# Another packing of expert rows into blocks: 64 fixed rows for experts 1 to 4, 32 for 0 and 5, and eleven sorted places

## The chip, the core and the metric

The kernel runs on one core of one Trainium2 chip. The time is device microseconds of one execution, and smaller is better. A profile is one execution taken by the hardware profiler: TensorE is PE (matmuls) and PEld (loads of the stationary weights into the array, which overlap matmuls), VectorE is DVE, ScalarE is ACT, GpSimd is POOL, SyncE is SP. SP issues nearly all transfers of weights.

## What is computed

Two layers over 512 tokens of width 1024: a state-space mixer in layer 0, sparse attention in layer 1, and behind each a mixture of experts, on which the change works. Each token picks one of four groups and two of the four experts in it, so 512 tokens make 1024 rows for 16 experts. Each expert is a gated pair of products up to 256 and one back down:

```python
g_val, g_idx = lax.top_k(g_prob, 1)
in_group = jnp.take_along_axis(e_logits, g_idx[:, :, None], axis=1)[:, 0]
e_val, e_idx = lax.top_k(in_group, MOE_TOPK)
expert_id = g_idx * MOE_EXPERTS_PER_GROUP + e_idx
...
hid = jax.nn.silu(jnp.einsum('td,edf->tef', t, w1)) * jnp.einsum('td,edf->tef', t, w3)
out = jnp.einsum('tef,efd->td', hid * combine[..., None].astype(hid.dtype), w2)
```

w1 and w3 are 1024 x 256 per expert, w2 is 256 x 1024, all float32: three pieces of 1 MiB.

## The kernel before

**Blocks.** The expert stage works through blocks of 128 rows: RUNS = 11 of them, and up to OVER = 14 more that run only when the others overflow. Which rows belong to which expert is fixed by tables (lines 60 to 71). FIRST_ROWS gives the first six experts a fixed number of rows: 32 for experts 0 to 3, 64 for 4 and 5. ITEM_ROWS lists thirteen sorted places behind them (256, 160, three of 32, two of 128, six of 64), and ITEM_RANK says which place goes to the expert with the how-manieth largest rest. The ranking is done on the chip, since the counts come from the router: VectorE counts and ranks (`moe`, lines 2216 on, with constants from `routing_constants`, lines 2160 to 2179), TensorE turns places into lists of tokens, POOL gathers the rows of each block from DRAM (`gather`, line 741).

**One block on TensorE** (`moe`, lines 1105 on). `turn_rows` transposes the gathered rows, `up` multiplies them with w1 and w3 (8 steps of 128 over the width, a result of 512 columns), `turn_hidden` transposes the gated result, `down` multiplies with w2 (2 x 2 steps). A block with rows of several experts issues each step once per expert, each with its own columns of the stationary operand and its own rows of the result (`SIDES`, `up_part`, `down`):

```python
for k in ks:
    for _, s, rows in sides(n):
        last = mm(bank[2 + par][rows, :], xgT[par][:, k, rows], w13[s][:, :, k, :], k, KD)
```

A float32 matmul shows in the trace as two passes. Blocks before: 0 holds four experts of 32 rows; 1 two of 64; 2, 3 and 4 one of 128; 5 four of 32; 6 and 7 one of 128; 8, 9 and 10 two of 64. The order on TensorE is `up(b)`, `turn_hidden(b-1)`, `turn_rows(b+1)`, `down(b-1)`; for the last block one step of `up` stands ahead of `down(9)` and the rest behind it.

**Weights.** Six slots hold an expert's three pieces each; RING says in which order loads use them. The first six loads (the fixed experts) go out ahead of the stage. Loads 6 and up are the sorted places, issued by SP in order (`moe_loads`): the up pieces of load j wait until the last block that used load j-6 has done its up products (`LAST_BLOCK`), and the down piece of a place follows behind the place that W2_AFTER names, when the down products of that block are done. SP works strictly in order, so one wait holds up all loads behind it.

Of the kernel before, what the change touches and what calls it, by code (L numbers as in the profile page):

```python
# [20 lines left out]
ALU = mybir.AluOpType  # L21
# [3 lines left out]
P = 128  # L25
# [31 lines left out]
NG, EG = 4, 4  # L57
NE = NG * EG
FH = 256
FIRST_ROWS = (32,) * 4 + (64,) * 2  # L60
ITEM_RANK = (0, 1, 10, 11, 12, 2, 3, 4, 5, 6, 7, 8, 9)
ITEM_ROWS = (256, 160) + (32,) * 3 + (128,) * 2 + (64,) * 6
FIRST, ITEMS = len(FIRST_ROWS), len(ITEM_ROWS)
LOADS = FIRST + ITEMS
LOAD_AT = tuple(sum((FIRST_ROWS + ITEM_ROWS)[:j]) for j in range(LOADS + 1))
FIRST_RUNS = LOAD_AT[FIRST] // P
RUNS = LOAD_AT[LOADS] // P
OVER = 14
NB = RUNS + OVER
W2_AFTER = (2, 4, 5, 5, 5, 6, 8, 10, 10, 12, 12, 12, 12)  # L70
RING = (0, 1, 2, 5, 3, 4)
SIDES = tuple(tuple((j, max(LOAD_AT[j] - b * P, 0), min(LOAD_AT[j + 1] - b * P, P)) for j in range(LOADS)
                    if LOAD_AT[j] < (b + 1) * P and LOAD_AT[j + 1] > b * P) for b in range(RUNS)
              ) + tuple(((LOADS + ob, 0, P),) for ob in range(OVER))
LAST_BLOCK = tuple(max(b for b in range(NB) if any(j == k for k, _, _ in SIDES[b])) for j in range(LOADS + OVER))
assert FIRST_ROWS == (32,) * 4 + (64,) * 2 and ITEM_RANK == (0, 1, 10, 11, 12, 2, 3, 4, 5, 6, 7, 8, 9)
assert LOAD_AT[FIRST] == FIRST_RUNS * P and LOAD_AT[LOADS] == RUNS * P and sorted(ITEM_RANK) == list(range(ITEMS))
NOT_FIRST = 4096.0
TO_BLOCK = 1.5 * 2 ** 30
assert NT == 4 and P == 128 and NOT_FIRST >= NB * P  # L80
# [42 lines left out]
def build(nc, t):  # L123
    with ExitStack() as ctx:
        def sb(name, shape, dt=F32):
            return ctx.enter_context(nc.sbuf_tensor(name, shape, dt))
# [46 lines left out]
        def cell(j):  # L173

            return RING[j % 6]

# [37 lines left out]
        iota = sb("iota", [P, P])  # L214
# [39 lines left out]
        slot = [wts[:, i * EXPERT_SLOT:(i + 1) * EXPERT_SLOT] for i in range(4)] + [work[:, 18944 - EXPERT_SLOT:]]  # L254
# [59 lines left out]
        less_first, first_at, first_end, keybase, item_rank = (mv(NE) for _ in range(5))  # L314
# [18 lines left out]
        looked = pickT.rearrange("p t r -> p (t r)").rearrange("p (a e n) -> p a e n", a=2, e=NE)  # L333
        perm_rows = pickT.rearrange("p t r -> p (t r)")[:, 0:ITEMS * NE].rearrange("p (n e) -> p n e", e=NE)
        late_pick = pickT.rearrange("p t r -> p (t r)")
        pick = [slot[1][:, c * 512:(c + 1) * 512] for c in range(2)]
        low_w2 = work[:, 18944 - EXPERT_SLOT - 2 * D:18944 - EXPERT_SLOT]
        assert mv.at <= 18944 - EXPERT_SLOT - 2 * D, mv.at

# [73 lines left out]
        def filled(eng, filling, ob):  # L413

            return eng.If(ob < filling)
# [16 lines left out]
        def _(sp):  # L432
# [44 lines left out]
            def load_up(l, e, s, i):  # L477
                src = t[("moe_w1", "moe_w3")[i]][l].rearrange("e (p k) f -> e p k f", k=KD)[bass.DynSlice(e, 1)].rearrange("o p k f -> (o p) k f")
                sp.dma_start(w13[s][:, i], src).then_inc(sem(f"exp13_{s}.{l}"), 16)

            def load_expert(l, e, s):
                for i in range(2):
                    load_up(l, e, s, i)
# [6 lines left out]
            def load_w2(l, e, s):  # L490
                src = t["moe_w2"][l].rearrange("e (p k) n -> e p k n", k=2)[bass.DynSlice(e, 1)].rearrange("o p k n -> (o p) k n")
                sp.dma_start(w2s[s], src).then_inc(sem(f"exp2_{s}.{l}"), 16)
# [20 lines left out]
            load_ada(11, ada[0], sem("ada_in"))  # L513
            sp.wait_ge(sem("d_late"), 2)
            load_wo(7)
            load_expert(0, 2, 2)
            load_w2(0, 2, 2)
            for e in range(2):
                sp.wait_ge(sem("pe_wo"), 3 + e)
                load_expert(0, e, e)  # L520
                load_w2(0, e, e)

            def moe_loads(l):
                if l == 0:
                    load_up(0, 3, 5, 1)
                    load_w2(0, 3, 5)
                    store_rows(0, 0)
                    store_rows(0, 1)
                    sp.wait_ge(sem("pe_wo"), CT // 2 - 2 + NT)
                    load_up(0, 3, 5, 0)  # L530
                    load_w2(0, 4, 3)
                    store_rows(0, 2)
                    store_rows(0, 3)
                    sp.wait_ge(sem("xn_stored.0"), count("xn_stored.0", 16 * NT))
                    sp.wait_ge(sem("pe_rt.0"), count("pe_rt.0", 1))
                    load_expert(0, 4, 3)
                    sp.wait_ge(sem("n_tr.1"), count("n_tr.1", KD))
                    load_expert(0, 5, 4)
                    load_w2(0, 5, 4)
                else:  # L540
                    sp.wait_ge(sem("pe_pv"), 8)
                    load_up(1, 3, 5, 0)
                    for tt in range(3):
                        store_rows(1, tt)
                    sp.wait_ge(sem("pe_xo"), 2 * NT)
                    load_expert(1, 2, 2)
                    load_up(1, 3, 5, 1)
                    load_w2(1, 2, 2)
                    store_rows(1, 3)
                    load_w2(1, 3, 5)  # L550
                    load_w2(1, 4, 3)
                    sp.wait_ge(sem("xn_stored.1"), count("xn_stored.1", 16 * NT))
                    sp.wait_ge(sem("n_tr.3"), count("n_tr.3", KD))
                    sp.wait_ge(sem("gath1_0"), 16)
                    load_expert(1, 5, 4)
                    load_w2(1, 5, 4)
                sp.wait_ge(sem(f"over_ids.{l}"), count(f"over_ids.{l}", 1))

                def item_w2(e, j):

                    sp.wait_ge(sem(f"pe_o.{l}"), count(f"pe_o.{l}", LAST_BLOCK[j - 6] + 1))
                    load_w2(l, e, cell(j))

                for j in range(FIRST, LOADS):
                    e = sp.value_load(permi[0:1, j - FIRST:j - FIRST + 1], min_val=0, max_val=NE - 1)
                    sp.wait_ge(sem(f"pe_h.{l}"), count(f"pe_h.{l}", LAST_BLOCK[j - 6] + 1))
                    load_expert(l, e, cell(j))
                    for n in range(ITEMS):
                        if W2_AFTER[n] == j - FIRST:
                            e = sp.value_load(permi[0:1, n:n + 1], min_val=0, max_val=NE - 1)  # L570
                            item_w2(e, FIRST + n)

                filling = overflow(sp, l)
                sp.wait_ge(sem(f"a_pick.{l}"), count(f"a_pick.{l}", 1))
                for ob in range(OVER):
                    with filled(sp, filling, ob):
                        e = sp.value_load(ovi[0:1, ob:ob + 1], min_val=0, max_val=NE - 1)
                        j = LOADS + ob
                        sp.wait_ge(sem(f"pe_h.{l}"), count(f"pe_h.{l}", LAST_BLOCK[j - 6] + 1))
                        load_expert(l, e, cell(j))  # L580
                        item_w2(e, j)
# [22 lines left out]
                             ).then_inc(sem("wo_dsa_in"), 16)  # L604
            sp.wait_ge(sem("pe_qkv"), NT + 2)
            for e in range(2):
                load_expert(1, e, e)
                load_w2(1, e, e)
            load_expert(1, 4, 3)
            moe_loads(1)  # L610
            for i in range(NT):
                sp.wait_ge(sem("x_up.4"), count("x_up.4", i + 1))
# [7 lines left out]
        def _(pool):  # L620
# [33 lines left out]
            def item_places():  # L654

                rest = [0] * (NE - ITEMS)
                steps(item_table[:, 0], list(LOAD_AT[FIRST:LOADS]) + rest)
                steps(item_table[:, 1], list(ITEM_ROWS) + rest)
                pool.drain()
# [1191 lines left out]
        def _(dve):  # L1851
# [308 lines left out]
            def routing_constants():  # L2160

                dve.memset(less_first, 0.0)
                dve.memset(first_at, 0.0)
                dve.drain()
                dve.memset(less_first[:, 0:4], -32.0)
                dve.memset(less_first[:, 4:6], -64.0)
                dve.tensor_scalar(first_at[:, 0:4], iota[:, 0:4], 32.0, None, ALU.mult)
                dve.tensor_scalar(first_at[:, 4:6], iota[:, 0:2], 64.0, float(P), ALU.mult, ALU.add)
                dve.tensor_copy(item_rank[:, 0:2], iota[:, 0:2])
                dve.tensor_copy(item_rank[:, 2:5], iota[:, 10:13])  # L2170
                dve.tensor_copy(item_rank[:, 5:13], iota[:, 2:10])
                dve.tensor_copy(item_rank[:, 13:], iota[:, 13:NE])
                dve.drain()
                dve.tensor_scalar(row_base[:, 0], bc(less_first, NT), 1.0 / P, None, ALU.mult)
                dve.tensor_scalar(row_base[:, 1], bc(first_at, NT), 1.0 / P, None, ALU.mult)
                dve.tensor_tensor(first_end, first_at, less_first, ALU.subtract)
                stt(keybase, less_first, float(NE), iota[:, 0:NE], ALU.mult, ALU.subtract)
                dve.tensor_scalar(same_expert, rep(pref[:], NE), float(NT), None, ALU.is_lt)
                dve.memset(base2[:, 0:1], float(RUNS * P))
                dve.drain()  # L2180
# [470 lines left out]
```

## Time and profile before

| what | us |
|---|---|
| median of 3 runs | 1241.75 (1241.37 to 1243.92) |
| the profiled execution | 1239.62 |
| its span, first to last instruction | 1237.9 |
| expert stage of layer 0, first gather to last block | about 589 to 742 |
| expert stage of layer 1 | about 1062 to 1216 |
| TensorE busy in the span | 1156.8 (93%) |

The summary gives busy time per engine and, for the chain of work that ended last, shares by engine. A list of waits names who waited for whom. A table by stage gives busy time per engine, granted clock and DMA share in chosen stretches. The timeline merges like instructions that follow each other; what stands in brackets is the idle time of the engine ahead of the row and what ended it.

### The profile page before, as it was taken

Reading aid. Unit: us, or ns where it says so; the run is one execution under the profiler, and the core shown is the slowest. Engines: PE = TensorE matmul, PEld = TensorE weight load, DVE = VectorE, ACT = ScalarE, POOL = GpSimd, SP = SyncE. Lnnn points to the kernel's source line nnn. Section 1 sums busy time; section 2 is a strip of 40 time slices with the busy share of each in tenths; the row PEclk is TensorE's granted clock in tenths of the full one; section 3 lists DMA queues with packets and bytes.
Section 4 is the critical chain, followed back from the end, with each engine's and each line's share of the span. In section 5 each row is a group of like instructions: output and inputs, shape, how many; then the busy total and the mean of one; then the engine's idle time right before and its main releaser. Section 6 shows DMA issues by size and latency. Waiting matters only on the chain.

```text
span 1237.9 us, 15413 instructions
## 1 busy us (share of the span) xinstructions
PE 1156.8 (93%) x4959; PEld 619.4 (50%) x4959; DVE 665.7 (54%) x1474; ACT 361.7 (29%) x913; POOL 183.9 (15%) x285
## 2 busy tenths in 40 slices
PE   4999999999999999998899979999889999899977
PEld 3565666656666555445344424443554444444422
DVE  2368677676776754437643317138875434743224
ACT  2134444444444422002112114112254542012210
POOL 1012232322323223000100021101110000100002
PEclk9999999999999999999999989999999999999988
DMA  9940985527255172478599969100191004799985
GB/s 324 360 136 19 331 271 196 198 75 262 89 191 211 63 294 113 164 317 341 218 420 422 420 266 326 39 0 1 32 312 65 1 1 163 267 419 422 420 343 200
DMA packets 99549, 269.57 MB, mean 218 GB/s; under 512 B 17517, under 2 KB 50589, under 8 KB 84752
## 3 DMA queue, kind: packets, MB, share of 16 engines
q1 hardware_dynamic: 81088, 233.07, 50.3%
q10 hardware_dynamic: 12912, 19.43, 4.8%
q0 software_dynamic: 5472, 16.14, 3.7%
q8 instruction: 37, 0.61, 0.2%
q14 instruction: 40, 0.33, 0.1%
HBM read 255.56 MB, written 24.71 MB: 226 GB/s over the span
## 4 chain that ended last, share of the span: by engine, by line
PE 64%; issue 12%; DVE 9%; DMA 7%; DVEq 3%; ACT 2%; POOL 1%; SPq 1%; POOLq 0%; ACTq 0%
PE bank L784 51%; DMA wts<-in_moe_w 5%; PE bank L959 2%; DVE work L1866 2%; DMA work<-in_ada_w 1%; PE bank L1263 1%; DVE wts L1866 1%; POOL work L774 1%; PE bank L1150 1%; PE bank L1398 1%; PE bank L1385 1%; DVE work L1855 1%; PE bank L967 1%; DVEq L1881 1%; ACT work L1473 1%
## 5 line engine op out<-in xcount | busy, mean ns | idle before, releaser
L784 PE MATMUL bank<-wts 128*128 128x512 f32 (+1 forms) x1312 | 456.3, 500 | 0.7 <-DVE work L1866 0.5
L784 PE MATMUL bank<-wts,work 128*128 128x512 f32 (+2 forms) x1088 | 381.3, 599 | 8.0 <-DVEq L2341 4.7
L784 PEld LDWEIGHTS bank<-wts 128*128 128x128 f32 x1312 | 244.4, 190 | 176.0 <-issue 159.9
L784 PEld LDWEIGHTS bank<-wts,work 128*128 128x128 f32 (+2 forms) x1088 | 141.2, 158 | 183.3 <-issue 170.9
L784 PE MATMUL bank<-work 128*64 128x512 f32 (+4 forms) x368 | 132.0, 551 | 15.8 <-DMA wts<-in_moe_w 10.3
L1473 ACT ACTIVATE work<-bank 128x512 f32<-128x512 f32 (+2 forms) x123 | 65.1, 547 | 189.3 <-PE bank L784 114.2
L1866 DVE SCALAR_TENSOR_TENSOR work<-work 128x512 f32<-128x512 f32 (+5 forms) x125 | 94.6, 758 | 27.5 <-ACT work L1770 19.2
L1866 DVE SCALAR_TENSOR_TENSOR work<-work,bank 128x256 f32<-128x256 f32 x54 | 22.6, 419 | 127.3 <-ACT work L1697 106.3
L1866 DVE SCALAR_TENSOR_TENSOR wts<-wts,cond 128x1024 f32<-128x1024 f32 x68 | 87.9, 1292 | 4.1
L784 PEld LDWEIGHTS bank<-work 128*64 128x64 f32 (+2 forms) x368 | 42.7, 148 | 61.8 <-issue 52.1
L1697 ACT ACTIVATE work<-bank 128x256 f32<-128x256 f32 x22 | 8.5, 384 | 212.3 <-PE bank L784 212.3
L741 POOL DMA_INDIRECT work<-xn_rows,work x22 | 22.2, 1010 | 211.3 <-PE bank L1150 149.6
L705 POOL TENSOR_TENSOR work<-work 128x256 f32<-128x256 f32 x32 | 27.8, 868 | 170.1 <-DVE work L2109 126.6
L2358 DVE TENSOR_TENSOR work<-bank,work 128x512 f32<-128x512 f32 x22 | 15.2, 692 | 66.2 <-PE bank L784 66.0
L666 POOL TENSOR_TENSOR rstd<-ssq,expo 128x1 f32<-128x1 f32 x16 | 10.4, 653 | 254.3 <-ACT ssq L1483 254.3
L1688 ACT ACTIVATE work<-bank,modcol,acol 128x128 f32<-128x128 f32 x88 | 33.1, 457 | 49.7 <-PE bank L1150 49.7
L784 PE MATMUL bank<-xn,work 128*64 128x512 f32 (+1 forms) x96 | 42.6, 594 | 2.8 <-DMA wts<-in_moe_w 2.8
L1607 ACT ACTIVATE work<-work 128x128 f32<-128x128 f32 x128 | 40.4, 387 | 1.2 <-DMA work<-running_sums 1.2
L1479 ACT ACTIVATE xn<-x_res 128x1024 f32<-128x1024 f32 x16 | 16.8, 1051 | 81.6 <-DVE x_res L2158 65.2
L1817 ACT ACTIVATE xn<-xn,work 128x128 f32<-128x128 f32 (+3 forms) x64 | 35.1, 550 | 19.1 <-DVE work L2573 19.1
L1629 ACT ACTIVATE work<-work 128x256 f32<-128x256 f32 x32 | 13.3, 417 | 90.0 <-POOL work L707 90.0
L2569 DVE CUSTOM_DVE_ANT_0 xn<-bank,work 128x128 f32<-128x128 f32 (+3 forms) x64 | 27.6, 487 | 22.0 <-PE bank L1398 18.0
(267 smaller groups left out, 1313.4 us busy)
## 6 DMA issues: line engine op xcount, KB each, us to landing
wts<-in_moe_w SPq DMA_DIRECT2D x78, 1024.0 KB, 19.0
wts<-in_ada_w SPq DMA_DIRECT2D x10, 4096.0 KB, 13.4
work<-in_moe_w SPq DMA_DIRECT2D x24, 1024.0 KB, 23.5
wts<-in_ssd_w_in SPq DMA_DIRECT2D x15, 1024.0 KB, 10.5
xn<-in_moe_w SPq DMA_DIRECT2D x12, 1024.0 KB, 23.7
slot_rows<-work ACTq DMA_DIRECT2D x20, 512.0 KB, 8.1
wts<-in_ssd_w_in SPq DMA_DIRECT2D x16, 512.0 KB, 12.0
work<-running_sums ACTq DMA_DIRECT2D x32, 256.0 KB, 3.7
```

Source lines behind the costliest of these rows:

```text
L705: pool.tensor_tensor(yb, yb, skip, ALU.add)
L741: pool.indirect_dma_start(xg[b % 2], None, xn_dram[l], bass.IndirectOffsetOnAxis(ap=idx[:, b:b + 1], axis=0), bounds_check=SEQ - 1, oob_is ...
L784: return pe.matmul(out, lhsT, rhs, start=(k == 0), stop=(k == n - 1))
L959: last = pe.matmul(bank[6][:, h * HD:(h + 1) * HD], wmat[:, h, :], xdt[:, h * HD:(h + 1) * HD], start=True, stop=True)
L1473: return act.activation(out, in_, ACT.Copy)
L1479: act.activation(xn[:, tt], x[:, tt], ACT.Square, accum_out=ssq[:, i, tt:tt + 1])
L1607: act.activation(sums[j % 2][:, h, :], sums[j % 2][:, h, :], ACT.Relu, bias=gacs[par][:, j, h:h + 1], scale=-1.0)
L1688: act.activation(xgT[par][:, 4 + k, :], bank[1][:, k * P:(k + 1) * P], ACT.Identity, bias=modcol[:, 3 * i, 4 + k:5 + k], scale=acol[:, i, ...
L1817: act.activation(Sm[u % 2][:, i, 0:w], Sm[u % 2][:, i, 0:w], ACT.Exp, bias=nmx[:, kv, i:i + 1], accum_out=rsum[:, tt % 2, 4 * kv + i:4 * k ...
L1866: return dve.scalar_tensor_tensor(out=out, in0=a, scalar=s, in1=b, op0=op0, op1=op1)
L2358: dve.tensor_tensor(yo[par][:, 0:512], bank[6][:], gatebc[:, 0:512], ALU.mult)
L2569: dve.tensor_tensor_reduce(out=Sm[u % 2][:, i, 0:w], in0=bank[i][:, 0:w], in1=sel[:, tt, 0:w], scale=HD ** -0.5, scalar=-3e38, op0=ALU.add ...
```

## The change

Experts 1 to 4 get 64 fixed rows, experts 0 and 5 get 32, and FIRST_EXPERT holds the order in which they are laid out and loaded. Eleven sorted places are left: 64, 256, 160, 32, 64, 128, 128 and four of 64; the two lowest ranks of before lose theirs. All rows together stay 1408, so RUNS stays 11. W2_AFTER, RING, the slot that holds a scratch matrix (`pick`) and the constants of the routing follow.

```diff
-FIRST_ROWS = (32,) * 4 + (64,) * 2
-ITEM_RANK = (0, 1, 10, 11, 12, 2, 3, 4, 5, 6, 7, 8, 9)
-ITEM_ROWS = (256, 160) + (32,) * 3 + (128,) * 2 + (64,) * 6
+FIRST_ROWS = (64,) * 4 + (32,) * 2
+FIRST_EXPERT = (1, 2, 3, 4, 0, 5)
+ITEM_RANK = (4, 0, 1, 10, 5, 2, 3, 6, 7, 8, 9)
+ITEM_ROWS = (64, 256, 160, 32, 64) + (128,) * 2 + (64,) * 4
...
-W2_AFTER = (2, 4, 5, 5, 5, 6, 8, 10, 10, 12, 12, 12, 12)
-RING = (0, 1, 2, 5, 3, 4)
+W2_AFTER = (2, 2, 4, 5, 5, 6, 8, 10, 10, 10, 10)
+RING = (0, 1, 5, 2, 3, 4)
...
-        pick = [slot[1][:, c * 512:(c + 1) * 512] for c in range(2)]
+        pick = [slot[0][:, c * 512:(c + 1) * 512] for c in range(2)]
...
-                load_expert(0, e, e)
-                load_w2(0, e, e)
+                load_expert(0, FIRST_EXPERT[e], e)
+                load_w2(0, FIRST_EXPERT[e], e)
...
-                dve.memset(less_first[:, 0:4], -32.0)
-                dve.memset(less_first[:, 4:6], -64.0)
-                dve.tensor_scalar(first_at[:, 0:4], iota[:, 0:4], 32.0, None, ALU.mult)
-                dve.tensor_scalar(first_at[:, 4:6], iota[:, 0:2], 64.0, float(P), ALU.mult, ALU.add)
-                dve.tensor_copy(item_rank[:, 0:2], iota[:, 0:2])
-                dve.tensor_copy(item_rank[:, 2:5], iota[:, 10:13])
-                dve.tensor_copy(item_rank[:, 5:13], iota[:, 2:10])
-                dve.tensor_copy(item_rank[:, 13:], iota[:, 13:NE])
+                dve.memset(less_first[:, 0:6], -32.0)
+                dve.memset(first_at[:, 0:1], float(LOAD_AT[4]))
+                dve.memset(first_at[:, 5:6], float(LOAD_AT[5]))
+                dve.drain()
+                dve.memset(less_first[:, 1:5], -64.0)
+                dve.tensor_scalar(first_at[:, 1:5], iota[:, 0:4], 64.0, None, ALU.mult)
+                dve.tensor_copy(item_rank[:, 0:1], iota[:, 4:5])
+                dve.tensor_copy(item_rank[:, 1:3], iota[:, 0:2])
+                dve.tensor_copy(item_rank[:, 3:4], iota[:, 10:11])
+                dve.tensor_copy(item_rank[:, 4:5], iota[:, 5:6])
+                dve.tensor_copy(item_rank[:, 5:7], iota[:, 2:4])
+                dve.tensor_copy(item_rank[:, 7:11], iota[:, 6:10])
+                dve.tensor_copy(item_rank[:, 11:], iota[:, 11:NE])
```

The other loads of fixed experts change in the same way as the one shown. The new blocks: 0 holds experts 1 and 2, 1 holds 3 and 4 (two of 64 each); 2 holds experts 0 and 5 with 32 rows each and place 0 with 64; 3 and 4 place 1; 5 place 2; 6 the last 32 rows of place 2, place 3 with 32 and place 4 with 64; 7 and 8 one of 128; 9 and 10 two of 64.

TensorE, layer 0, the up products of block 2 and what follows (bank2 receives them; wts, xn and work are the buffers in which the slots lie). Before, one expert:

```order
L784 MATMUL bank7<-wts,work 32x512 x3
L784 MATMUL bank7<-work 32x512
L784 MATMUL bank2<-wts,work 128x512 x8
L1186 MATMUL bank4<-ident,work 128x128 x2
L1150 MATMUL bank0<-ident,work 128x128 x4
```

And now, three experts, of which the last of eight steps is shown, and what follows it:

```order
L786 MATMUL bank2<-wts,work 32x512
L786 MATMUL bank2<-xn,work 32x512
L786 MATMUL bank2<-wts,work 64x512
L1188 MATMUL bank4<-ident,work 128x128 x2
L1152 MATMUL bank0<-ident,work 128x128 x4
```

The eight matmuls with 128 rows became 24, and in each step two with 32 rows of the result are followed by one with 64. Block 6 reads the same, with other slots.

TensorE, layer 0, the down products of the block that held four experts (block 5; bank6 and bank7 receive the two halves). Before:

```order
L784 MATMUL bank6<-wts,work 32x512 x2
L784 MATMUL bank6<-work 32x512
L784 MATMUL bank6<-wts,work 32x512 x3
L784 MATMUL bank6<-work 32x512
L784 MATMUL bank6<-wts,work 32x512
L784 MATMUL bank7<-wts,work 32x512 x2
```

And now the down products of block 6:

```order
L786 MATMUL bank6<-work 32x512
L786 MATMUL bank6<-wts,work 32x512
L786 MATMUL bank6<-wts,work 64x512
L786 MATMUL bank7<-work 32x512
L786 MATMUL bank7<-wts,work 32x512
L786 MATMUL bank7<-wts,work 64x512
```

Each step of four matmuls with 32 rows became one of three matmuls with two sizes.

## Rows read from the trace of the kernel before

**Rows 1.** The page: busy time by engine, and the last chain's shares.

```profile
PE 1156.8 (93%) x4959; PEld 619.4 (50%) x4959; DVE 665.7 (54%) x1474; ACT 361.7 (29%) x913; POOL 183.9 (15%) x285
PE 64%; issue 12%; DVE 9%; DMA 7%; DVEq 3%; ACT 2%; POOL 1%; SPq 1%; POOLq 0%; ACTq 0%
```

**Rows 2.** List of waits: engine, line, awaited; us in total, times, longest.

```profile
PE bank L784 <- DMA wts<-in_moe_w: 13.1, 4, 5.4
```

**Rows 3.** Table by stage: stretch, its length, busy us by engine, clock, DMA share.

```profile
653.00:664.00 11.00, 11.00 (x78) 3.78 (x77) 3.10 (x8) 1.64 (x5) 0.99 (x1) 1.00 1.02 425
711.00:735.00 24.00, 17.39 (x78) 6.54 (x77) 4.70 (x10) 2.76 (x7) 0.54 (x1) 0.86 0.67 278
```

**Rows 4.** DMA view of 600 to 735 us, in 40 slices, and by queue.

```profile
GB/s 0 0 170 425 416 424 426 419 399 433 418 419 426 427 409 425 425 416 421 430 414 416 428 420 414 421 433 408 424 431 415 420 420 430 425 416 346 165 0 155
DMA packets 8362, 49.71 MB, mean 368 GB/s; under 512 B 1239, under 2 KB 1239, under 8 KB 3360
...
q1 hardware_dynamic: 5616, 40.90, 72.5%
```

**Rows 5.** TensorE's timeline, layer 0, last block: start, us, line, operation, idle ahead.

```profile
718.00 0.61 PE L784 MATMUL bank<-xn,work 128*64 128x512 f32 x1 [1.66 <-DMA wts<-in_moe_w]
718.01 0.64 PE L784 MATMUL bank<-wts,work 128*64 128x512 f32 x1
...
724.03 1.09 PE L784 MATMUL bank<-work 128*64 128x512 f32 x1 [4.95 <-DMA wts<-in_moe_w]
...
728.11 0.59 PE L784 MATMUL bank<-work 128*64 128x512 f32 x1
```

**Rows 6.** TensorE's timeline, layer 1, last block.

```profile
1191.70 0.61 PE L784 MATMUL bank<-xn,work 128*64 128x512 f32 x1 [1.13 <-DMA wts<-in_moe_w]
...
1198.17 1.09 PE L784 MATMUL bank<-work 128*64 128x512 f32 x1 [5.39 <-DMA wts<-in_moe_w]
...
1202.40 0.59 PE L784 MATMUL bank<-work 128*64 128x512 f32 x1
```

**Rows 7.** VectorE's timeline, layer 0, routing constants and first routing operation.

```profile
575.38 0.07 DVE L2162 MEMSET work<- 128x16 f32 x1
...
576.73 0.06 DVE L2179 MEMSET work<- 128x1 f32 x1
576.87 0.24 DVE L1855 TENSOR_TENSOR work<-bank,rstd 128x80 f32<-128x80 f32 x1
```

**Rows 8.** TensorE's timeline, layer 0, blocks 2 to 8.

```profile
641.77 10.47 PE L784 MATMUL bank<-wts,work 128*128 128x512 f32 x24
...
668.40 7.03 PE L784 MATMUL bank<-xn,work 128*128 128x512 f32 x16
...
691.68 7.09 PE L784 MATMUL bank<-wts,work 128*64 128x512 f32 x32
```

**Rows 9.** TensorE's timeline, layer 0, block 0 with four experts.

```profile
598.13 0.63 PE L784 MATMUL bank<-wts,work 128*32 128x512 f32 x3
598.15 0.62 PE L784 MATMUL bank<-work 128*32 128x512 f32 x1
598.55 0.63 PE L784 MATMUL bank<-wts,work 128*32 128x512 f32 x3
```

**Rows 10.** Timeline of matmuls and weight loads (PEld), layer 0, between widths.

```profile
640.22 0.20 PEld L1186 LDWEIGHTS bank<-ident,work 128*128 128x128 f32 x1 [0.24 <-issue]
...
640.65 0.39 PE L1186 MATMUL bank<-ident,work 128*128 128x128 f32 x2
...
656.72 0.11 PEld L784 LDWEIGHTS bank<-wts,work 128*32 128x32 f32 x2 [0.76 <-issue]
...
616.49 0.59 PE L784 MATMUL bank<-xn,work 128*64 128x512 f32 x1
617.01 0.31 PEld L1186 LDWEIGHTS bank<-ident,work 128*128 128x128 f32 x2 [0.81 <-issue]
```

**Rows 11.** The page: the gathers of rows, with count.

```profile
L741 POOL DMA_INDIRECT work<-xn_rows,work x22 | 22.2, 1010 | 211.3 <-PE bank L1150 149.6
```

More of the change, by code:

```diff
@@ L75 @@
 LAST_BLOCK = tuple(max(b for b in range(NB) if any(j == k for k, _, _ in SIDES[b])) for j in range(LOADS + OVER))
-assert FIRST_ROWS == (32,) * 4 + (64,) * 2 and ITEM_RANK == (0, 1, 10, 11, 12, 2, 3, 4, 5, 6, 7, 8, 9)
-assert LOAD_AT[FIRST] == FIRST_RUNS * P and LOAD_AT[LOADS] == RUNS * P and sorted(ITEM_RANK) == list(range(ITEMS))
+assert FIRST_ROWS == (64,) * 4 + (32,) * 2 and FIRST_EXPERT == (1, 2, 3, 4, 0, 5)
+assert ITEM_RANK == (4, 0, 1, 10, 5, 2, 3, 6, 7, 8, 9)
+assert LOAD_AT[LOADS] == RUNS * P and sorted(ITEM_RANK) == list(range(ITEMS))
 NOT_FIRST = 4096.0
@@ L515, in _ @@
             load_wo(7)
-            load_expert(0, 2, 2)
-            load_w2(0, 2, 2)
+            load_expert(0, FIRST_EXPERT[3], 2)
+            load_w2(0, FIRST_EXPERT[3], 2)
             for e in range(2):
                 sp.wait_ge(sem("pe_wo"), 3 + e)
-                load_expert(0, e, e)
-                load_w2(0, e, e)
+                load_expert(0, FIRST_EXPERT[e], e)
+                load_w2(0, FIRST_EXPERT[e], e)
             def moe_loads(l):
                 if l == 0:
-                    load_up(0, 3, 5, 1)
-                    load_w2(0, 3, 5)
+                    load_up(0, FIRST_EXPERT[2], 5, 1)
+                    load_w2(0, FIRST_EXPERT[2], 5)
                     store_rows(0, 0)
@@ L529, in moe_loads @@
                     sp.wait_ge(sem("pe_wo"), CT // 2 - 2 + NT)
-                    load_up(0, 3, 5, 0)
-                    load_w2(0, 4, 3)
+                    load_up(0, FIRST_EXPERT[2], 5, 0)
+                    load_w2(0, FIRST_EXPERT[4], 3)
                     store_rows(0, 2)
@@ L535, in moe_loads @@
                     sp.wait_ge(sem("pe_rt.0"), count("pe_rt.0", 1))
-                    load_expert(0, 4, 3)
+                    load_expert(0, FIRST_EXPERT[4], 3)
                     sp.wait_ge(sem("n_tr.1"), count("n_tr.1", KD))
-                    load_expert(0, 5, 4)
-                    load_w2(0, 5, 4)
+                    load_expert(0, FIRST_EXPERT[5], 4)
+                    load_w2(0, FIRST_EXPERT[5], 4)
                 else:
                     sp.wait_ge(sem("pe_pv"), 8)
-                    load_up(1, 3, 5, 0)
+                    load_up(1, FIRST_EXPERT[2], 5, 0)
                     for tt in range(3):
@@ L545, in moe_loads @@
                     sp.wait_ge(sem("pe_xo"), 2 * NT)
-                    load_expert(1, 2, 2)
-                    load_up(1, 3, 5, 1)
-                    load_w2(1, 2, 2)
+                    load_expert(1, FIRST_EXPERT[3], 2)
+                    load_up(1, FIRST_EXPERT[2], 5, 1)
+                    load_w2(1, FIRST_EXPERT[3], 2)
                     store_rows(1, 3)
-                    load_w2(1, 3, 5)
-                    load_w2(1, 4, 3)
+                    load_w2(1, FIRST_EXPERT[2], 5)
+                    load_w2(1, FIRST_EXPERT[4], 3)
                     sp.wait_ge(sem("xn_stored.1"), count("xn_stored.1", 16 * NT))
@@ L554, in moe_loads @@
                     sp.wait_ge(sem("gath1_0"), 16)
-                    load_expert(1, 5, 4)
-                    load_w2(1, 5, 4)
+                    load_expert(1, FIRST_EXPERT[5], 4)
+                    load_w2(1, FIRST_EXPERT[5], 4)
                 sp.wait_ge(sem(f"over_ids.{l}"), count(f"over_ids.{l}", 1))
@@ L606, in _ @@
             for e in range(2):
-                load_expert(1, e, e)
-                load_w2(1, e, e)
-            load_expert(1, 4, 3)
+                load_expert(1, FIRST_EXPERT[e], e)
+                load_w2(1, FIRST_EXPERT[e], e)
+            load_expert(1, FIRST_EXPERT[4], 3)
             moe_loads(1)
```

## The prediction

> **What bounds the kernel now.** I read the summary first. TensorE is busy 93% of the span, and of the chain that ended last 64% is TensorE and 7% DMA [rows 1], so a change counts if it alters the time of TensorE's stream or one of the waits that interrupt it. Next come the waits: TensorE's matmuls wait for expert weights four times, 13.1 us in all [rows 2]. The table by stage places them. In the middle of each expert stage TensorE is busy for the whole of a window (11.00 of 11 us), while at its end, in layer 0, the stretch 711 to 735 holds only 17.39 us of work in 24, at a mean clock of 0.86 [rows 3]. In the middle, then, matmuls set the pace; at the end, weights do.
>
> Why weights at the end: in the window 600 to 735 the DMA engines run at 399 to 433 GB/s in every slice but the first three and the last four, 49.71 MB, of which the queue with the weights brings 40.90 MB, that is 13 sorted places of three 1 MiB pieces [rows 4]. The stage's transfers are as long as the stage.
>
> The timeline shows the price of each wait. Layer 0: the last block begins after a wait of 1.66 us, the second-last block's down products after 4.95 us more, and after that five rounds of matmuls take 4.08 us (724.03 to 728.11) instead of 5 x 0.43 = 2.15, at the lower clock, so 1.9 us more [rows 5]. Layer 1: 1.13 and 5.39 us, and 4.23 us for five rounds (1198.17 to 1202.40), so 2.1 us more [rows 6]. Together 13.1 + 4.0 = 17.1 us.
>
> **Part 1: two sorted places fewer per layer.** The row total stays 1408, eleven blocks, so no block goes. What goes is 2 x 3 x 1.05 MB = 6.3 MB of weights per layer. At 420 GB/s the 49.71 MB become 43.4 MB and take 103 us instead of 118: about 15 us of slack where 6.6 us of waiting stood. What is late next? I followed the new issue order with a price of 3 us per piece (1.05 MB at the weights' part of the rate, 420 x 40.90 / 49.71 = 345 GB/s [rows 4], since gathers and stores run beside them). The gates on SP's queue are now: places 0 and 1 after block 0's up products, 2 and 3 after block 1's, 4 to 6 after block 2's, 7 after block 4's, 8 to 10 after block 6's. The last three start at about 675, where block 6's up products end (668.40 and 7.03 us) [rows 8], and bring six up pieces by about 698; block 10 wants its own at 716.3, where the wait of 1.66 us ahead of 718.00 begins [rows 5]. The four down pieces of places 7 to 10 wait for block 6's down products, which end ahead of the matmuls of 691.68 [rows 8]; those of block 9 land by about 704, against 716. All others lead by more. So the wait goes to nothing, and TensorE is the next to be late. I take the full -17.1 us; the least is -13.1, if the slow rounds stay although the idle time ahead of them goes.
>
> Initial loads keep number, slots and sizes: only which expert lies where changes. Block 0 now needs two of them, block 1 the next two, block 2 the last two, each one block later than before or at the same one, so no wait comes in there. POOL fills its table at the kernel's start under the first layer's scan; nothing waits for that.
>
> **Part 2: constants on VectorE.** Four instructions come into the routing constants, and one pipeline drain. They stand directly ahead of the routing: the last constant starts at 576.73 and the first routing operation at 576.87 with no idle time, and block 0 waits for the routing. The sixteen constants in all start between 575.38 and 576.73, 0.09 us each with their two drains [rows 7]; five more are 0.45 us per layer, +0.9 us in all, and nothing hides it. Two lists that shrink from 13 to 11 lie beside block 0's gather and are worth nothing.
>
> **Part 3: two blocks of 32, 32 and 64 rows.** This decides the sign. Blocks with one expert cost 24 passes of a 512-column matmul (16 up, 8 down), 10.47 us, 0.43 us each [rows 8]. A block with four 32-row experts has four times as many, but takes no longer: four of them, one per group of 32 columns of the array, start within 0.02 us (598.13 and 598.15), and the next four come 0.42 us later [rows 9]. Two of 64 columns share in the same way [rows 5]. So experts of one block are free as long as they share a round. All blocks before hold experts of one width: 32, 64 or 128 columns. Nowhere does the trace show two widths within a round, and the change makes two blocks per layer in which each step goes 32, 32, 64.
>
> What does the trace show when widths follow each other? Between matmuls of one width the next weights are loaded while the last matmul still runs: the weight side pauses 0.24 us, even where the program passes to another kind of work behind a semaphore (640.22, the transposes of the hidden rows, loaded ahead of their first matmul at 640.65) [rows 10]. When the width changes, no load runs ahead: TensorE's weight side sits idle 0.76 us going from 128 to 32 columns at 656.72, and 0.81 us going from 64 back to 128 at 617.01; and there the next work starts 0.52 us after the last round's start at 616.49, instead of 0.43 [rows 10]. No semaphore explains this: "issue" means that the profile shows no wait. I read it as: a new width begins only when the array has emptied. In these rows old and new width also lie on the same columns, so they can't separate "the width is another" from "the columns are taken"; but with one width columns being taken does not stop a weight load from running ahead, and that makes me choose the first.
>
> The Trainium skill, "TensorEngine Tiling (Array Packing)", section "Tiling Modes", states this as a rule: tiles of one mode work in parallel, and changing the mode, not just the tile, drains the engine. It speaks against this change. By that rule the sum of this section is a loss of some 34 us; read without it, as a matter of columns alone, it is a gain of 16 us.
>
> The price if a change of width empties the array: a step's two 32-column experts run their two passes side by side, then the 64-column expert its two. That is 2 x 0.43 = 0.86 us more per step; 8 up and 4 down steps make 10.3 us per mixed block. Within them the width changes 15 + 7 = 22 times (entry and exit are paid before too: six blocks per layer are narrow before and after), at 0.52 - 0.43 = 0.09 us each, 2.0 us. So 12.3 us per mixed block, and two blocks in two layers: +49.2 us. All of it lies on the path, since TensorE is busy throughout these windows [rows 3]. Bounds: nothing, if the three share a round (less than nothing is excluded, as a round can't be shorter than one pass); and, above, if a change costs a whole matmul and load (0.59 + 0.11 - 0.43 = 0.27 us [rows 10]), 88 x 0.18 = 15.8 us more, +65.0.
>
> **Sum.** Profiled execution 1239.6 us, span 1237.9: 1239.6 - 17.1 + 0.9 + 49.2 = 1272.6. That execution lies 2.1 us under the median of the runs (1241.75), so I put the forecast at 1275 us.
>
> **Rivals.**
> (a) Faster: the three experts share a round. The place is the mixed block's step; the price of part 3 becomes zero, and it decides as long as the extra is under 4 us per mixed block (16.2 / 4). 1239.6 - 17.1 + 0.9 = 1223.4, as a run about 1225. For it: 32-column groups visibly run independently of each other [rows 9], and the 64 columns of the third expert are groups that the other two don't touch. The Trainium skill, "TensorE: Matmul & The Clock Gate", Part 3, describes the array as 32x32 sub-arrays chosen by masks that work at once, which favours this rival; no row has two widths side by side to agree or disagree. Against it: the idle weight loads at each change of width.
> (b) Half: one of the two passes overlaps, say because the wide expert's first pass follows the narrow ones' first at once. +25 instead of +49: 1248.4, as a run about 1250. Nothing in the rows points to it.
> (c) The change doesn't do what it says: eleven places don't hold the rows and an extra block runs. The trace has 22 gathers, eleven per layer [rows 11], so none runs now. Routed as the reference routes these inputs, layer 1's expert 5 has 63 rows for 64 places (32 fixed and a place of 32), and every other expert fits as well; the kernel would have to route two rows otherwise. It would add a block of 10.5 us [rows 8] and three pieces of 3 us that nothing hides: 1275 + 19.5 = 1294.5.
>
> **How the numbers follow.** Part 3 as forecast 0.66, (a) 0.25, (b) 0.06, (c) 0.03. A measurement can tell about 0.2%, 2.5 us, from no change. (a) is faster by 1.3%; the forecast, (b) and (c) are slower by over 0.2%; 0.02 goes to no change, for a mixture in between, out of (b). So faster 0.25, same 0.02, slower 0.73. The forecast's own range is 1267 (a change of width costs nothing beyond the lost overlap, -7.9) to 1290 (nearly the whole +15.8). Since (a) alone holds more than 0.2, the range reaches down to it: 1222 to 1290.
>
> **What would show it.** In the changed kernel's timeline, blocks 2 and 6 of each layer: 24 rounds at 0.43 us with three starts within 0.03 us (rival (a)), or 32-column and 64-column matmuls taking turns every 0.96 us, 1.92 us per step, with the weight side idle before each turn (forecast; up products of 15 instead of 7 us, down products of 7.5 instead of 3.5). No wait for expert weights in TensorE's list of waits, and no slow clock at block 10, in either case: if a wait for weights remains, part 1 is wrong. The weights' queue in the expert stage falls by 6.3 MB. The forecast fails if the first reading shows, since nothing else in the change costs more than a microsecond.

## The result, and the profile after

| | us, median | runs | ratio to the kernel before, 95% interval |
|---|---|---|---|
| before | 1241.74 | 4 (1241.37 to 1243.92) | |
| after | 1277.34 | 4 (1275.32 to 1281.11) | 1.0286 [1.0259, 1.0313] |

The changed kernel is slower by 35.6 us. Its profiled execution took 1276.79 us with a span of 1275.0, that is 37.1 more than the span before. The page of the changed kernel, against [rows 1]:

```profile
PE 1209.1 (95%) x4863; PEld 625.9 (49%) x4863; DVE 665.5 (52%) x1482; ACT 362.0 (28%) x913; POOL 184.1 (14%) x287
...
PE 80%; DVE 8%; DVEq 3%; DMA 3%; ACT 2%; issue 2%; SPq 0%; ACTq 0%; POOLq 0%
...
L786 PE MATMUL bank<-wts 128*128 128x512 f32 (+1 forms) x1312 | 457.6, 501 | 2.1 <-DMA wts<-in_dsa_w_in 1.6
...
L743 POOL DMA_INDIRECT work<-xn_rows,work x22 | 22.2, 1009 | 256.4 <-PE bank L1152 194.1
```

TensorE issues 96 matmul passes fewer and is busy 52.3 us longer. The gathers are still 22, as in [rows 11]: no extra block ran. One small wait is longer: 1.6 us for the sparse attention's first weights (`in_dsa_w_in`), behind layer 0's experts, which took 0.20 in the trace of before.

Where the time is added: the timeline of TensorE and its weight loads in block 2 of layer 0. One step, and the start of the next, against the one-expert blocks of [rows 8] and the weight side of [rows 10]:

```profile
623.45 0.62 PE L786 MATMUL bank<-xn,work 128*32 128x512 f32 x1
623.47 0.11 PEld L786 LDWEIGHTS bank<-wts,work 128*32 128x32 f32 x1
623.47 0.11 PEld L786 LDWEIGHTS bank<-xn,work 128*32 128x32 f32 x1
623.89 0.59 PE L786 MATMUL bank<-wts,work 128*32 128x512 f32 x1
623.90 0.59 PE L786 MATMUL bank<-xn,work 128*32 128x512 f32 x1
624.42 0.19 PEld L786 LDWEIGHTS bank<-wts,work 128*64 128x64 f32 x2 [0.84 <-issue]
624.42 1.62 PE L786 MATMUL bank<-wts,work 128*64 128x512 f32 x3
625.42 0.11 PEld L786 LDWEIGHTS bank<-wts,work 128*32 128x32 f32 x1 [0.81 <-issue]
625.43 0.11 PEld L786 LDWEIGHTS bank<-xn,work 128*32 128x32 f32 x1
625.43 0.62 PE L786 MATMUL bank<-xn,work 128*32 128x512 f32 x1
```

The two narrow experts run their two passes together (0.45 us from the first to the second). Then the weight side stands idle for 0.84 us, and the wide expert's weights go in only when its own first matmul starts (both at 624.42), 0.52 us after the second narrow pass. The row at 624.42 merges three records: the wide expert's two passes, and one narrow one of the next step. A window of the same timeline that opens behind the first wide pass shows the second by itself:

```profile
624.90 0.59 PE L786 MATMUL bank<-wts,work 128*64 128x512 f32 x1
```

It starts 0.48 us after the first. The next step's narrow weights go in at 625.42, 0.52 us after that, with the weight side idle for 0.81 us again. One step thus takes 0.45 + 0.52 + 0.48 + 0.52, about 1.98 us, where a one-expert block takes two passes of 0.43; all steps of the mixed blocks have these four intervals within 0.01 us. The eight up steps of block 2 last from 623.45 to 639.32, where the transposes behind them begin: 15.87 us, against 7.03 for a block with one expert [rows 8], or 15.87 / 8 = 1.984 per step. So the twelve steps of a mixed block cost 12 x (1.984 - 0.86) = 13.5 us more. The four down steps come at the same pace:

```profile
654.41 0.62 PE L786 MATMUL bank<-work 128*32 128x512 f32 x1
...
656.39 0.62 PE L786 MATMUL bank<-work 128*32 128x512 f32 x1
...
658.38 0.62 PE L786 MATMUL bank<-work 128*32 128x512 f32 x1
```

Where time went away: no wait of TensorE for `in_moe_w` is left in the whole list of waits, where [rows 2] had 13.1 us. The table by stage of the changed kernel, against [rows 3], with the stretch 735 to 745 added in which the last block now begins (columns: stretch, length, then busy us on PE, PEld, DVE, ACT, POOL, granted clock, DMA share, GB/s):

```profile
711.00:735.00 24.00, 24.00 (x84) 9.07 (x85) 8.69 (x24) 4.33 (x12) 0.99 (x1) 1.00 0.98 407
735.00:745.00 10.00, 10.00 (x46) 4.55 (x42) 4.36 (x11) 2.28 (x6) 0.00 (x0) 1.00 0.02 9
```

The last block of layer 0 in the timeline, against [rows 5]:

```profile
744.05 1.08 PE L786 MATMUL bank<-wts,work 128*64 128x512 f32 x4
745.71 0.64 PE L786 MATMUL bank<-wts,work 128*64 128x512 f32 x1 [0.58 <-ACT work L1475]
...
746.18 0.59 PE L786 MATMUL bank<-wts,work 128*64 128x512 f32 x1
```

TensorE is busy up to 745 and at the full clock (2.4 GHz, 1.00); the one idle time shown behind that, 0.58 us, ends with ScalarE and not with a transfer. The rounds that took 0.82 us in the mean at the lower clock are back at 0.43 to 0.47. The transfers have slack now. DMA view of 600 to 745 us in 40 slices, against [rows 4]:

```profile
GB/s 5 0 66 424 421 433 419 381 409 427 371 278 419 363 432 418 249 290 393 425 422 431 182 194 0 0 0 45 416 390 394 428 424 425 418 434 314 118 0 0
DMA packets 7209, 42.25 MB, mean 291 GB/s; under 512 B 1137, under 2 KB 1137, under 8 KB 2976
...
q1 hardware_dynamic: 4752, 34.61, 58.8%
```

The weights' queue brings 34.61 MB, that is 33 pieces instead of 39, and there are slices of 0 GB/s in mid-stage: transfers wait for slots, that is for TensorE, no longer the other way round (SP waits up to 30.3 us for TensorE's matmuls ahead of an up piece in this stage).

### The profile page after: what moved, and what is told of

The parts are those of the page before. It is cut to its first block, busy times and chain, and to the rows that moved or that the text cites. A ratio compares the mean times of both kernels' runs of the same rounds, so it can differ in the third digit from the quotient of the medians.

```text
span 1275.0 us, 15173 instructions
## 1 busy us (share of the span) xinstructions
PE 1209.1 (95%) x4863; PEld 625.9 (49%) x4863; DVE 665.5 (52%) x1482; ACT 362.0 (28%) x913; POOL 184.1 (14%) x287
## 4 chain that ended last, share of the span: by engine, by line
PE 80%; DVE 8%; DVEq 3%; DMA 3%; ACT 2%; issue 2%; SPq 0%; ACTq 0%; POOLq 0%
PE bank L786 67%; PE bank L961 2%; DMA work<-in_ada_w 1%; PE bank L1152 1%; DVE work L1868 1%; DVE wts L1868 1%; DMA wts<-in_dsa_w_in 1%; PE bank L1400 1%; PE bank L1387 1%; PE bank L1292 1%; PE bank L833 1%; DVE work L1857 1%; ACT work L1475 1%; PE bank L969 1%; DVEq L1883 1%
## 5 line engine op out<-in xcount | busy, mean ns | idle before, releaser
L786 PE MATMUL bank<-wts,work 128*128 128x512 f32 (+2 forms) x992 | 411.2, 601 | 6.1 <-DVE work L1939 2.4
L786 PEld LDWEIGHTS bank<-wts,work 128*128 128x128 f32 (+2 forms) x992 | 136.6, 162 | 217.6 <-issue 205.9
L786 PE MATMUL bank<-work 128*64 128x512 f32 (+4 forms) x400 | 148.2, 549 | 7.5 <-DVEq L2348 3.3
L786 PEld LDWEIGHTS bank<-work 128*64 128x64 f32 (+2 forms) x400 | 49.2, 159 | 72.6 <-issue 60.2
L961 PEld LDWEIGHTS bank<-work 128*128 128x128 f32 x256 | 32.5, 191 | 4.5 <-DVE work L2097 3.2
## 6 DMA issues: line engine op xcount, KB each, us to landing
wts<-in_ada_w SPq DMA_DIRECT2D x10, 4096.0 KB, 13.5
xn<-in_moe_w SPq DMA_DIRECT2D x8, 1024.0 KB, 10.3
```

Source lines behind the costliest of these rows:

```text
L786: return pe.matmul(out, lhsT, rhs, start=(k == 0), stop=(k == n - 1))
L961: last = pe.matmul(bank[6][:, h * HD:(h + 1) * HD], wmat[:, h, :], xdt[:, h * HD:(h + 1) * HD], start=True, stop=True)
```

## Experiments

Theory: in a block with two widths each change of width lets the array run empty, so nothing overlaps across it. Rivals: a third expert (its weights, its small matmuls) costs by itself; or another part of the change does.

**The wide expert in two halves.** The edit to the changed kernel's `up_part` and `down`, which run over `tiles(n)` where they ran over `sides(n)`:

```diff
+                def tiles(n):
+                    wide = len(SIDES[n]) == 3
+                    return [(j, s, slice(lo, lo + 32)) for j, s, rows in sides(n)
+                            for lo in range(rows.start, rows.stop, 32)] if wide else sides(n)
```

> The changed kernel, but in blocks 2 and 6 of each layer the expert with 64 rows is issued as two matmuls of 32 rows with the same weights, so that each step has four matmuls of one width. Theory (a change of width empties the array): the four share a round, a step takes 0.86 us instead of 1.985, 12 steps in 4 blocks give back 4 x 13.5 = 54 us of the changed kernel's 1277: about 1223, faster than both kernels. Rival (what costs is three sets of weights in a block, or more small matmuls): no gain, 1277 or above.

Measured: 1224.96 us, ratio to before 0.986 [0.984, 0.9879]. With the same weights and results and 96 passes more, it is 52.4 us faster than the changed kernel, and faster than both kernels. Its timeline, block 2 of layer 0:

```profile
624.11 0.62 PE L786 MATMUL bank<-xn,work 128*32 128x512 f32 x1
624.12 1.03 PE L786 MATMUL bank<-wts,work 128*32 128x512 f32 x3
624.57 0.59 PE L786 MATMUL bank<-xn,work 128*32 128x512 f32 x1
624.57 1.01 PE L786 MATMUL bank<-wts,work 128*32 128x512 f32 x3
625.00 0.59 PE L786 MATMUL bank<-xn,work 128*32 128x512 f32 x1
625.00 1.01 PE L786 MATMUL bank<-wts,work 128*32 128x512 f32 x3
```

A new round starts every 0.43 us (624.57, 625.00), four tiles in each, as in the four-expert block of [rows 9]. Three experts do share a round when all tiles have one width.

**One expert fewer.** Two tiles of 64 in the mixed blocks; one narrow expert is left out:

```diff
+                def tiles(n):
+                    got = sides(n)
+                    if len(got) == 3:
+                        got = [(got[0][0], got[0][1], slice(0, 64)), got[2]]
+                    return got
```

> The changed kernel, but blocks 2 and 6 of each layer leave one of the experts with 32 rows out: its rows are multiplied with the other one's weights, as one matmul with 64 rows beside the third expert's 64. All loads and waits stay. Theory (the cost is the mixture of widths): nothing of part 3 is left, about 1223, the same as with the 64 rows split in two. Rival (weights of a third expert cost something of their own, on the queue or in the array): this one is faster than the split one by that cost.

Measured: 1225.34 us (ratio to before 0.9865 [0.9844, 0.9886]), the same as the split kernel within 0.4 us. A third set of weights costs nothing on TensorE that can be measured; its transfers stay in both kernels.

**The same matmuls, grouped by width.**

```diff
-                    for k in ks:
-                        for _, s, rows in sides(n):
+                    for part in widths(n):
+                        for k in ks:
+                            for _, s, rows in part:
```

`widths(n)` gives the two narrow experts and then the wide one; `down` is changed in the same way.

> The changed kernel, but blocks 2 and 6 do all steps of the two experts with 32 rows first and all of the expert with 64 rows behind them; matmuls, weights and results are the same, the width changes once in the up and once in the down products instead of 15 and 7 times. Theory: two rounds of width 32 and two of width 64 per step remain, 4 x 0.43 = 1.72 us, and 20 changes per block go. A step of 1.985 us becomes 1.72, 12 x 0.265 = 3.2 us per block, about 13 us in four blocks: 1264. Rival (a change costs only the lost overlap): 1277. Rival (the order alone kept them apart): 1223.

Measured: 1266.33 us, ratio 1.0199 [1.0176, 1.0222]; 11.0 us less than the changed kernel, for 20 changes fewer in each of four blocks: 11.0 / 80 = 0.138 us per change. The one change left in the up products of block 2:

```profile
629.40 0.59 PE L786 MATMUL bank<-xn,work 128*32 128x512 f32 x1
629.83 0.59 PE L786 MATMUL bank<-wts,work 128*32 128x512 f32 x1
...
630.36 1.07 PE L786 MATMUL bank<-wts,work 128*64 128x512 f32 x2
```

0.53 us from the last narrow round to the first wide one, where rounds of one width come 0.43 apart. This separates the two parts of the loss: about 11 us are the changes, and the other 41.4 (1266.33 - 1224.96) are rounds that the widths don't share (48 steps of 0.86 us are 41.3).

**One mixed block less.** In block 2 alone the wide expert is split (`wide = n == 2`), block 6 stays mixed.

> The changed kernel with the 64 rows split in two matmuls of 32 in block 2 of each layer, and block 6 left mixed. Theory (each mixed block costs its own 13 us, nothing absorbs it): half way between the split kernel's 1225.0 and the changed one's 1277.3, 1251. Rival (block 6, late in the stage, delays less or hides another wait): under 1245 or over 1257.

Measured: 1250.46 us, ratio 1.007 [1.005, 1.009]. 26.9 us below the changed kernel and 25.5 above the split one: the blocks add up, nothing absorbs either.

**A mixed block in the kernel before.** Block 5 of each layer, without its fourth expert, all else as before:

```diff
+                def tiles(n):
+                    got = sides(n)
+                    if n == 5:
+                        got = got[:2] + [(got[2][0], got[2][1], slice(64, 128))]
+                    return got
```

> The kernel before, with its thirteen places, but in block 5 of each layer the last two experts with 32 rows become one matmul with 64 rows and the third one's weights (the fourth expert of that block is left out). One mixed block per layer, no other part of the change. Theory: 13.5 us more per layer, of which the waits for weights behind it (6.6 us, and 2 us of slow clock) take up part if the loads don't wait for this block: 1242 + 2 x 13.5 = 1269 at most, 1252 at least. In the trace, steps of 1.98 us with 32 and 64 columns taking turns. Rival (mixing costs nothing by itself): 1242.

Measured: 1251.16 us, ratio 1.008 [1.0059, 1.0101]: 9.1 us for two mixed blocks, at the lower end of what was expected (1252 at least). The steps are those of the changed kernel, 1.98 us (the narrow passes of each step stand in one row here, and so do the wide ones):

```profile
660.28 1.05 PE L784 MATMUL bank<-wts,work 128*32 128x512 f32 x4
661.27 1.07 PE L784 MATMUL bank<-work 128*64 128x512 f32 x2
662.27 1.05 PE L784 MATMUL bank<-wts,work 128*32 128x512 f32 x4
```

But the stretch in which the last block begins (at 731.08 in this kernel) shows none of the gap that [rows 3] have there: 23.62 us of work in 24, at full clock, and no wait for `in_moe_w` is left in the list of waits:

```profile
718.00:742.00 24.00, 23.62 (x113) 8.45 (x112) 8.82 (x21) 3.15 (x8) 0.92 (x1) 1.00 0.69 284
```

2 x 13.5 us more work, less the 17.1 us of weight waits and slow rounds that it covers, is 9.9. So a mixed block comes cheap as long as the weights are later than TensorE; the change makes the weights early first, and then every mixed block costs its full 13.5 us.

**Fewer weights, same order.** The kernel before, with less of each sorted place loaded (old weights stand in for the rest):

```diff
-                    load_expert(l, e, cell(j))
+                    load_expert(l, e, cell(j), 7)
...
-                    load_w2(l, e, cell(j))
+                    load_w2(l, e, cell(j), 832)
```

The added numbers are steps of the up pieces (of 8) and columns of the down piece (of 1024).

> The kernel before, order of TensorE unchanged, but each of the thirteen sorted places loads 7 of 8 rows of steps of its up pieces and 832 of 1024 columns of its down piece; the rest keeps old weights, so those products are not of the expert's. The bytes are those of 11.1 places. Part 1 alone. Theory (what the two places fewer bring is less to transfer): the waits and the slow clock behind them go, 17.1 us: 1242 - 17 = 1225. Rival (the gain comes from the number of places, their turns through the slots and the down pieces' order): waits stay, 1235 to 1242.

Measured: 1224.12 us, ratio 0.986 [0.9839, 0.9882]: -17.7 us against its neighbours' 1241.84, and no wait for `in_moe_w` is left. The bytes alone make part 1.

**Do narrow matmuls cost something by themselves?** Two kernels, with all experts of 64 rows split: the one before (`wide = len(SIDES[n]) == 2`) and the changed one (`wide = len(SIDES[n]) > 1`).

> The kernel before with each expert of 64 rows (blocks 1, 8, 9, 10 of each layer) issued as two matmuls of 32 rows with the same weights; no block mixes widths before or after. Theory: four narrow matmuls share a round as two do, no change, 1242. Rival (more small matmuls cost something of their own, which would mean that splitting trades one cost for another): above 1244.

> The changed kernel with every expert of 64 rows issued as two matmuls of 32 rows, in all blocks with more than one expert. Theory: as with the two blocks alone, 1225, within 2; the change of width between block 1 and 2 goes and is worth a tenth of a microsecond. Rival (more small matmuls cost): above 1228.

Measured: 1247.69 us, ratio 1.0049 [1.0026, 1.0073], and 1230.11, ratio 0.9907 [0.9883, 0.9932]. Both miss the theory by some 5 us, as the rival has it. The timeline of the kernel with all experts split, below, does not place the cost in the matmuls: block 0's first six up steps, with 48 narrow passes, take 5.36 us, where the split kernel's 24 wide ones take 5.37. What stands out is layer 0's scatter (L1270), at the end of the stage. All kernels jump there over the code of unused blocks and stand for 2.6 to 4.3 us ahead of the first scatter matmul; this one stands a second time, amid the scatter, and the kernel before with its experts split does so for 3.34 us:

```profile
597.71 5.36 PE L786 MATMUL bank<-wts,work 128*32 128x512 f32 x48
...
736.81 2.19 PE L1270 MATMUL bank<-work 128*128 128x512 f32 x3 [3.79 <-issue]
742.81 6.48 PE L1270 MATMUL bank<-work 128*128 128x512 f32 x9 [3.81 <-issue]
```

No semaphore ends the second standstill. That made a new theory: the place of the scatter in TensorE's program, which the added instructions shift.

**Eight small matmuls more.** Of two columns each, put where TensorE waits for block 0's rows, in layer 0:

```diff
                 busy(4)
+                for _ in range(8 if l == 0 else 0):
+                    pe.matmul(bank[3][:, 0:2], ident[:], ones[:, 0:2], start=True, stop=True)
```

> The kernel with every 64 rows split (1230.1, in whose trace TensorE stands still for 3.8 us, with no wait shown, amid the scatter matmuls behind the jump over the unused blocks in layer 0), with eight matmuls of two columns put in while TensorE waits for block 0's rows in layer 0; they change nothing but the place of the later instructions in TensorE's program. Theory (the standstill is the program being fetched behind the jump, and hangs on where the jump lands): it moves out of the scatter, 1226. Rival (the narrow matmuls themselves cost the 5 us): it stays, 1230.

> The kernel before with its 64 rows split (1247.7, a standstill of 3.3 us at the same place) and the same eight small matmuls. Theory (place of the program behind the jump): 1243 to 1244. Rival (narrow matmuls cost): 1247.7.

Measured: 1224.17 us, ratio 0.985 [0.9813, 0.9887], and 1244.08, ratio 1.0018 [1.0, 1.0037]. Eight instructions more make the one 5.9 us faster, the other 3.6; no second standstill is left in either trace. The scatter of the first (the edit moved its line to 1272):

```profile
738.06 7.08 PE L1272 MATMUL bank<-work 128*128 128x512 f32 x12 [4.03 <-issue]
```

One standstill, and the twelve passes in one run of 7.08 us. From the first to the last pass the scatter took 12.48 us without the eight matmuls (736.81 to 742.81 + 6.48), so 5.4 of the 5.9 us lie here: 3.8 are the second standstill, and the rest is slow passes behind it, at a granted clock of 0.63 (743.0 to 749.5). With that taken out, splitting costs nothing in the changed kernel (1224.17 against 1224.96), and at most 0.4% in the one before, whose interval begins at no change; what the 4.0 us between its medians are stays open.

## Why the prediction came out as it did

The sum, with what the runs and the trace show in place of each term:

| term | forecast | shown |
|---|---|---|
| part 1, fewer weights | -17.1 | -17.7 (fewer bytes alone) |
| part 2, constants | +0.9 | +0.8 (trace) |
| part 3, mixed blocks | +49.2 | +52.4 (changed less split kernel); +54 (4 x 13.5, trace) |

From the profiled 1239.6: 1239.6 - 17.7 + 0.8 + 54 = 1276.7; that of the changed kernel took 1276.79. So close an agreement is partly luck. The sum leaves out the wait for `in_dsa_w_in`, 1.4 us longer, where the prediction allowed nothing else a microsecond; and in the lists of waits those for VectorE and the standstills ahead of the scatter are 1.7 us shorter. The forecast for this execution was 1272.6, that is 4.2 us short, nearly all of it in part 3. That the median came within 2.3 us of 1275 is in part luck too: 2.4 us were added for the step from the profiled execution to the median, and in the changed kernel that step is 0.55.

**Part 1** held. The four waits went, the slow clock with them, and the less-weight kernel shows that bytes alone are the cause. TensorE became the next to be late, as forecast: transfers pause in mid-stage.

**Part 2** came out near the forecast. The constants cost 0.30 us in layer 0 and 0.46 in layer 1, against 0.45 in each. The changed kernel's VectorE in layer 0, against [rows 7]:

```profile
577.37 0.07 DVE L2164 MEMSET work<- 128x16 f32 x1
...
579.16 0.24 DVE L1857 TENSOR_TENSOR work<-bank,rstd 128x80 f32<-128x80 f32 x1
```

From the first constant to the first routing operation it is 1.79 us, against 1.49. Layer 1, before and then now:

```profile
1050.14 0.07 DVE L2162 MEMSET work<- 128x16 f32 x1
...
1051.70 0.24 DVE L1855 TENSOR_TENSOR work<-bank,rstd 128x80 f32<-128x80 f32 x1
...
1069.38 0.07 DVE L2164 MEMSET work<- 128x16 f32 x1
...
1071.40 0.24 DVE L1857 TENSOR_TENSOR work<-bank,rstd 128x80 f32<-128x80 f32 x1
```

That is 2.02 against 1.56 us, of which 0.15 is idle time between two of the copies. The term charged the mean of 0.09 us for each of five new steps, the drains' share included; in layer 0 the added ones start 0.03 to 0.08 us after each other. Differences of this size are below what the runs can tell, and no run takes this term alone.

**Part 3** had the mechanism right, and one term too small. The reading of "issue" ahead of weight loads as an array that must run empty held on columns that do not overlap, which the rows of before could not show: the grouped kernel changes only the order, and gains; the split one changes only the width, and gains 52.4 of the 54 us. What the rows show is that the load and the start come late; that the array is empty by then stays a reading. The lost overlap was put at 10.3 us per block; 41 us in four blocks is what the grouped kernel still loses against the split one. The term that was mis-sized is the change of width: 0.09 us each, worked out from a passage from 64 to 128 columns [rows 10]. The start of the new width does come 0.09 us late, and in both directions (0.52 against 0.43, from 32 to 64 columns and back). What the term left out is the first round behind each change, which lasts 0.45 us with narrow tiles and 0.48 with wide ones. Together it is 0.26 us per step (1.984 less 4 x 0.43), so 0.13 per change, and the grouped kernel gains 0.138 for each change fewer. Over 88 changes that is some 4 us more than forecast. The rows of before held it: 16 rounds that follow a change, from 691.68, last 7.09 us where 16 that follow none, from 668.40, last 7.03 [rows 8].

The Trainium skill, "TensorEngine Tiling (Array Packing)", section "Tiling Modes", has the rule that different tiles can work in parallel, but that a change of the tiling mode drains the engine. The traces agree in both halves: 1.98 us per step with two modes, 0.86 with one. The loss of "some 34 us" that the prediction names beside this rule is that of all three parts, and comes to 33.0 by its terms.

**The rivals.** (a) fell: no row has two widths within a round. What spoke for it, groups of columns that run independently, holds for one width only, as the split and the changed kernel show. (b) fell with it: no pass of the wide expert overlaps. (c) did not occur, with 22 gathers. The point of decision in (a), 4 us per mixed block, was not near.

What the prediction did not see was the remedy: the wide expert in two halves keeps part 1 and pays nothing of part 3.

## What to carry to other kernels

Before packing work of different sizes into one block, look for the widths of the tiles that will follow each other: in all these traces tiles share the array only if their width is the same, and in the mixed blocks the wide tile cost nothing when it was issued as two of the narrow width. Price a change of shape by every interval that it lengthens: the start of the new shape, and the first round behind it. And when fewer transfers remove a wait, all work that the wait used to cover becomes payable: cost the parts of a change in the state that the other parts leave behind.

## What was not expected of the hardware

TensorE's time can hang on where its instructions lie. Behind the jump over unused blocks it stands for 2.6 to 4.3 us in layer 0 of every kernel (eleven of the twelve traces put that gap down to "issue"), and in two of them for another 3.3 to 3.8 us a few matmuls later; eight harmless instructions ahead of the jump take the second stop away. The fetch of the program behind the jump as its cause is inferred from that. The transfers of an instruction queue fit it. Its rows, of the page with all experts split, of the page with the eight matmuls more, and of the DMA view of the second standstill (738.99 to 742.80):

```profile
q8 instruction: 40, 0.66, 0.2%
...
q8 instruction: 39, 0.64, 0.2%
...
q8 instruction: 1, 0.02, 1.6%
```

The queue brings pieces of 16 KB: 35 to 37 in the kernels with 4767 to 4959 matmul passes, 40 in the two with 5343, and one fewer, 39, when eight matmuls are added to either. One piece comes within the second standstill. But one also comes amid the scatter that does not stop (739 to 745 of the kernel with the eight matmuls), so a piece alone does not make TensorE stand, and no row shows which part of the program it holds.

The Trainium skill, "Runtime: NRT & Kernel Launch", section "Instruction fetch mechanics", states that a taken branch to a target outside the window already fetched has to wait for the program to be fetched. The standstill right behind the jump agrees with it; the second one, two or three matmuls on, does so only if TensorE had used up what was fetched, which no row shows.

A change between 32 and 64 columns costs the same start in either direction (0.52 us instead of 0.43), and the first round behind it is longer as well, with wide tiles (0.48) more than with narrow ones (0.45). Why was not tried.
